# The residual kept in four PSUM accumulators through eight experts, with a twelfth pair of weight slots

### What is the reference?

```
logits = (h @ w_router).astype(float32)
top_vals, top_idx = lax.top_k(logits, 2)
combine = sum(one_hot(top_idx, 8) * softmax(top_vals)[..., None], axis=-2)
for e in range(8):
    y = y + combine[..., e:e+1] * ((silu(h @ w_gate[e]) * (h @ w_up[e])) @ w_down[e])
x = x + y
return rms_norm(x, g_final)
```

### What was edited?

All four `A` banks hold the residual from before expert 0 to the end (`hold`), and each expert's output is added there by its spread (`spread_outputs`); `add_outputs` and `last_spread` go. The weight of a token is put on the gated values (`weight_of`, `gated_slots`) and no longer on the output. Gate and up have one bank each (`GATE`, `UP`, the former `T`), so a group waits until the group before has been read out of them (`gate_bank_free`, `up_bank_free`). The normalized rows move (`rows_of`), and the space of `xs` and `xn` becomes a twelfth pair of slots from the thirteenth load on. Large experts take tiles of 64 and 32 columns in place of 32 alone, with fewer partial sums to add. The first gather covers 64 columns and goes block by block; the matrix that spreads an expert's output is turned in its group 1; the last expert's loads keep the plain order; the last piece of the output is sent by ScalarE's queue.

```
-        HELD = [T[1], A[1], A[3], T[0]]
+        HELD = A
+        GATE, UP = T
-            + [o_own])]
+            + [o_own, o_xs])]
+                elif pair == X_PAIR:
+                    sp.wait_ge(rows_ready, NB)
+                    sp.wait_ge(half_out, 2)
+                if g == X_AT:
+                    order.insert(0, X_PAIR)
...
             def wide_sums(e, j, u):
-                gate, up = A[j % 2], A[2 + j % 2]
                 act.wait_ge(unit_used, u + 3)
-                nc.scalar.activation(pT[QUARTER:2 * QUARTER, 0, :], gate[3 * QUARTER:, :], ACT.Copy).then_inc(wide_out, 1)
+                act.wait_ge(slots_turned, EG * e + j)
+                nc.scalar.activation(one_av[SMALL:WIDE], GATE[WIDE:, :], ACT.Copy).then_inc(halves_out, 1)
+                act.wait_ge(ff_ready[1], EG * e + j)
+                nc.scalar.activation(one_sg[:WIDE], GATE[:WIDE, :], ACT.Silu).then_inc(silu_done[1], 1)
                 act.wait_ge(unit_used, u + 4)
...
+                nc.scalar.activation(one_av[:SMALL], UP[SMALL:, :], ACT.Copy).then_inc(halves_out, 1)
...
+            def gated_slots(e, j, w):
+                dve.wait_ge(silu_done[1], EG * e + j + 1)
...
+                nc.vector.scalar_tensor_tensor(one_av[:w], one_av[:w], weight_of[:w], one_sg[:w], ALU.mult, ALU.mult
+                                               ).then_inc(ff_ready[1], 1)
+                turn_gated(e, j)
...
             def wide_gated(e, j):
...
+                dve.wait_ge(halves_out, copies(e, j, 2))
+                done(nc.vector.tensor_tensor(one_av[:SMALL], UP[:SMALL, :], one_av[:SMALL], ALU.add))
                 settle()
+                gated_slots(e, j, WIDE)
...
-            stir(6)
+            for b, h in ((1, 1), (1, 0)):
+                hold(b, h)
...
+            def gather_first():
+                w = slots_of(0)
+                for b in range(NB):
+                    pe.wait_ge(rows_ready, b + 1)
+                    pe.wait_ge(picked, b + 1)
+                    for k in range(KD):
...
+            def wide_pair(e, u, h):
...
+                for r in range(4):
+                    both(GATE, 0, r, wg, r == 0, r == 3)
+                    third(2, r, wg, r == 0, r == 3)
+                    last = third(3, r, wu, r == 0, r == 3)
+                last.then_inc(unit_used, 1)
+                for r in range(2):
+                    both(UP, 0, r, wu, r == 0, r == 1)
+                    last = both(UP, 1, 2 + r, wu, r == 0, r == 1)
+                last.then_inc(unit_used, 1)
...
+            def gate_bank_free(e, j):
+                if j:
+                    pe.wait_ge(silu_done[1], EG * e + j)
+
+            def up_bank_free(e, j):
+                if j:
+                    pe.wait_ge(ff_ready[1], EG * e + j)
+                else:
+                    pe.wait_ge(he_hi, tokens_before(e) + 8)
+
+            def downs(e, j):
+                if j:
+                    down(e, j)
+                if j == EG - 1:
+                    for i in range(2):
+                        gather_next(i, e + 1)
+                    down(e, EG)
...
             def wide_expert(e):
...
+                for j in range(EG):
                     u = group_unit(e, j)
+                    gate_bank_free(e, j)
+                    up_bank_free(e, j)
+                    wide_pair(e, u, 0)
                     between_halves(e, j)
+                    wide_pair(e, u + 2, 1)
+                    downs(e, j)
```

More of the change, by code:

```diff
@@ L264, in trunk @@
         pT = place("pT", [P, 2, N], F32)
-        halves = place("halves", [P, 2, N], F32, o_pT)
+        rows_of = place("rows_of", [P, NB, D], F32, o_sx)
+        gout = place("gout", [P, NB, D], F32, o_sx)
+        one_high = place("one_high", [P, N], F32R, o_o)
+        one_low = place("one_low", [P, N], F32R, o_o + 2048)
         o_cst = used[0]
@@ L292, in trunk @@
[L292 to L311, removed]
+        def table(at, name, shape, dt=F32):
+            size = 4
+            for n in shape[1:]:
+                size *= n
+            at[0] += (size + 31) // 32 * 32
+            return place(name, shape, dt, at[0] - (size + 31) // 32 * 32)
@@ new lines, in trunk @@
+        short, kept, late = [o_pj + 8192], [o_krt], [o_own]
+        lg = table(short, "lg", [P, NB, NE])
+        above = table(short, "above", [P, NB, NE, NE])
+        ties = table(short, "ties", [P, NB, NE, NE])
+        rank = table(short, "rank", [P, NB, NE])
+        mask = table(short, "mask", [P, NB, NE])
+        lmax = table(short, "lmax", [P, NB])
+        pe8 = table(short, "pe8", [P, NB, NE])
+        psum8 = table(short, "psum8", [P, NB])
+        most = table(short, "most", [P, 1])
@@ new lines, in trunk @@
+        outdone = table(short, "outdone", [P, NE, NE])
+        taken = table(short, "taken", [P, NE, NE])
+        key, small, excess, order = (table(short, f"turn_{n}", [P, NE]) for n in ("key", "small", "excess", "order"))
+        comb = table(kept, "comb", [P, NB, NE])
+        pos = table(kept, "pos", [P, NB, NE])
+        place_of, room, is_next = (table(kept, f"turn_{n}", [P, NE]) for n in ("place", "room", "is_next"))
+        turn_pos, turn_comb = (table(kept, f"turn_{n}", [P, NB, NE]) for n in ("pos", "comb"))
@@ new lines, in trunk @@
+        expert_at = table(kept, "expert_at", [P, NE], I32)
+        flag = table(kept, "flag", [P, 1], I32)
+        next_pos = table(kept, "next_pos", [P, NB])
+        next_comb = table(kept, "next_comb", [P, NB])
+        assert kept[0] <= o_krt + 512 and short[0] <= o_pj + 8192 + 3072
+        posc = table(late, "posc", [P, NB])
+        combc = table(late, "combc", [P, NB])
+        past = table(late, "past", [P, NB, AGAIN, NE])
+        comb_again = table(late, "comb_again", [P, NB, AGAIN, NE])
@@ L574, in trunk, with in_turn, copies, small_groups @@
         OUT = [DN, A[2:]]
-        COUNTS = [A[2]] + DN
+        COUNTS = DN + A[:1]
         def activated(e, j):
-            return aTs[:, j % 3] if e == NE - 1 else aTf[:, j % 2]
+            return aTf[:, j % 2]
+        def in_turn(e):
+            return e in (0, NE - 1)
         def is_small(e):
             return e in SMALL_AT
-        def in_turn(e):
-            return e in (0, NE - 1)
         def slots_of(e):
             return SMALL if is_small(e) else WIDE
[L593 to L599, removed]
+        def copies(e, j, i):
+            return 2 * (EG * e + j) + i
+        def small_groups(e, j):
+            return EG * SMALL_AT.index(e) + j
+        def tokens_before(e):
+            return 9 * e
         def turned_bank(j):
@@ L1026, in tokens_in @@
                 w = slots_of(e)
+                if e and i == 0:
+                    act.wait_ge(ff_ready[1], EG * e)
+                    nc.scalar.activation(weight_of[:w], bank[:w, P - 1:P], ACT.Copy).then_inc(he_hi, 1)
                 for kk in range(4):
@@ L1061, in wide_sums @@
[L1061 to L1066, removed]
@@ L1068, in output_high @@
-            def output_high(e, h):
-                act.wait_ge(unit_used, UM + (e + 1) * EU)
-                act.wait_ge(spread_full, 4 * e + 2 * h)
-                nc.scalar.activation(oe_high[:], DN[h][:], ACT.Copy).then_inc(oe_hi, 1)
+                nc.scalar.activation(one_av[:SMALL], UP[SMALL:, :], ACT.Copy).then_inc(halves_out, 1)
+            def output_high(e, h):
+                if e == NE - 1 and h == 0:
+                    act.wait_ge(half_out, 3)
+                else:
+                    act.wait_ge(unit_used, UM + (e + 1) * EU)
+                last_half = e == NE - 1 and h == 1
+                if not last_half:
+                    act.wait_ge(spread_full, 4 * e + 2 * h)
+                nc.scalar.activation((one_high if last_half else oe_high)[:], DN[h][:], ACT.Copy).then_inc(oe_hi, 1)
@@ L1080, in expert @@
                         output_high(e - 1, 1)
+                    if e == 0 and j == 0:
+                        act.wait_ge(cw_T, 1)
+                        nc.scalar.activation(weight_of[:SMALL], DN[1][:SMALL, 0:1], ACT.Copy).then_inc(cw_out, 1)
+                    if j == 1:
+                        act.wait_ge(picks_turned, e + 1)
+                        act.wait_ge(spread_full, 4 * e)
+                        for v in range(1 if is_small(e) else 2):
+                            nc.scalar.activation(slots_of_tokens[v][:], DN[0][:, v * SEQ:(v + 1) * SEQ], ACT.Copy
+                                                 ).then_inc(picks_out, 1)
                     if j < EG and is_small(e):
@@ L1084, in expert @@
                         wide_sums(e, j, u)
[L1085 to L1098, removed]
+                    if following and j == EG:
+                        for i in range(2):
+                            tokens_in(i, e + 1, T[i])
+                if not following:
                     nc.scalar.activation(st[:, 14:15], eps[:], ACT.Sqrt)
-                    act.wait_ge(unit_used, UM + NE * EU)
```

(258 more changed lines are left out.)

137 lines of the change are left out of this document (40 added, 97 removed).

### Where does the old version spend its time?

One profiled execution on the slowest core, in us unless ns is written; L12 is line 12 of the kernel. 1 busy time (PEld: TensorE's weight loads), 2 busy tenths in 40 slices (PEclk: granted clock), 3 DMA queues, 4 the chain that ended last, 5 costly groups with the idle time before them and its releaser, 6 DMA issues.

```text
span 1336.5 us, 20758 instructions
## 1 busy us (share of the span) xinstructions
PE 1316.1 (98%) x8610; PEld 712.3 (53%) x8610; DVE 676.7 (51%) x1353; ACT 457.7 (34%) x773; POOL 3.6 (0%) x9
## 2 busy tenths in 40 slices
PE   9999999999999999999999999999999999999987
PEld 7887888888888778333333333333333333333322
DVE  5768765554757775444343553342433443433533
ACT  6565564443555564312121212111212212112112
POOL 0000000000000000000000000000000000000000
PEclk9999999999999999999999999999999999999999
DMA  9742555544575368999999999999999999999995
GB/s 350 273 142 98 189 187 189 189 157 158 183 266 179 120 253 352 417 429 426 426 427 426 427 427 428 427 425 427 427 426 427 427 427 429 425 426 428 427 425 213
DMA packets 68531, 444.46 MB, mean 333 GB/s; under 512 B 4648, under 2 KB 10296, under 8 KB 46928
## 3 DMA queue, kind: packets, MB, share of 16 engines
q1 hardware_dynamic: 66832, 440.36, 81.7%
q10 hardware_dynamic: 1296, 2.12, 0.5%
q0 software_dynamic: 304, 0.60, 0.1%
HBM read 442.01 MB, written 1.05 MB: 332 GB/s over the span
## 4 chain that ended last, share of the span: by engine, by line
PE 88%; DMA 4%; DVE 3%; ACT 2%; issue 1%; SPq 0%; ACTq 0%; DVEq 0%
PE A L553 22%; PE A L548 13%; PE DN L553 11%; PE A L542 7%; PE A L544 7%; PE A L543 7%; PE DN L548 6%; DMA pair<-in_moe_w_down 3%; PE T L2237 2%; PE DN L542 2%; PE DN L544 2%; PE DN L543 2%; DMA xs<-in_x 1%; PE A L1998 1%; PE T L544 1%
## 5 line engine op out<-in xcount | busy, mean ns | idle before, releaser
L553 PE MATMUL A<-pair,heTf 128*32 128x512 f32 x2688 | 295.3, 592 | 0.0
L517 DVE TENSOR_TENSOR parts<-raw,parts 128x2048 fp32r<-128x2048 f32 (+3 forms) x83 | 180.1, 2174 | 97.8 <-ACT parts L510 97.8
L548 PE MATMUL A<-pair,heTf 128*64 128x512 f32 x448 | 199.1, 594 | 4.7 <-DMA pair<-in_moe_w_in 4.5
L549 PE MATMUL A<-pair,heTf 128*64 128x512 f32 x448 | 199.2, 594 | 0.0
L553 PEld LDWEIGHTS A<-pair,heTf 128*32 128x32 f32 x2688 | 86.1, 110 | 197.4 <-issue 197.4
L510 ACT ACTIVATE parts<-raw 128x2048 fp32r<-128x2048 f32 (+3 forms) x83 | 150.7, 1821 | 106.9 <-PE A L544 56.5
L542 PE MATMUL A<-parts,hTh 128*128 128x512 f32 (+2 forms) x432 | 167.7, 388 | 1.6 <-DVE parts L1212 0.9
L544 PE MATMUL A<-parts,hTl 128*128 128x512 f32 (+2 forms) x432 | 163.6, 379 | 0.0
L543 PE MATMUL A<-parts,hTh 128*128 128x512 f32 (+2 forms) x432 | 163.6, 379 | 0.0
L1680 DVE STREAM_TRANSPOSE aTf<-one_av 32x128 f32<-32x128 f32 x504 | 152.2, 302 | 11.5
L553 PE MATMUL DN<-pair,aTf 128*32 128x512 f32 x1344 | 149.5, 593 | 0.0
(11 more groups left out here) (359 smaller groups left out, 1460.4 us busy)
## 6 DMA issues: line engine op xcount, KB each, us to landing
pair<-in_moe_w_in SPq DMA_DIRECT2D x112, 2048.0 KB, 31.9
pair<-in_moe_w_down SPq DMA_DIRECT2D x55, 2048.0 KB, 32.8
raw<-in_w_in SPq DMA_DIRECT2D x22, 1024.0 KB, 6.5
raw<-in_dense_w_down SPq DMA_DIRECT2D x11, 1024.0 KB, 5.0
raw<-in_dense_w_gate SPq DMA_DIRECT2D x10, 1024.0 KB, 5.1
raw<-in_dense_w_up SPq DMA_DIRECT2D x10, 1024.0 KB, 5.0
raw<-in_w_out SPq DMA_DIRECT2D x8, 1024.0 KB, 5.3
raw<-in_w_br_mla SPq DMA_DIRECT2D x4, 1024.0 KB, 5.1
```

The costliest lines, as they stand in the source:

```text
L517: nc.vector.tensor_tensor(lo[:, :n], raw_of(u)[:, :n], hi[:, :n].bitcast(F32), ALU.subtract).then_inc(lo_done, 1)
L548: nc.tensor.matmul(o[:SMALL], even, w_even, start=start, stop=stop)
L549: return nc.tensor.matmul(o[SMALL:], odd, w_odd, start=start, stop=stop)
L553: return nc.tensor.matmul(o[at * QUARTER:(at + 1) * QUARTER], tokens, w, start=start, stop=stop, tile_position=(0, at * QUARTER))
```

### How fast was the old version?

| what | value |
|---|---|
| time, median of 3 | 1338.5 us (1338.26 to 1339.14) |
| the profiled execution: time, span | 1338.32 us, 1336.5 us |
| TensorE products busy | 1316.1 us (98%) |
| VectorE busy | 676.7 us (51%) |
| ScalarE busy | 457.7 us (34%) |
| DMA | 444.46 MB, mean 333 GB/s |
| granted TensorE clock, mean of the span | 0.998 |

### What was expected?

The weight stream was taken as the bound, with TensorE nearly bound; its terms, -1.9 + 8.5 + 2 + 1.8 - 3 = +7.4 us, met 7.1 us of slack. Forecast: 1338.0 us, 8 in 10 between 1335.0 and 1342.5.

### What happened to the run time?

The kernel now needs 19.6% more time.

The changed kernel takes 1601.8 us (median of 4, 1600.36 to 1602.17), before 1338.4 us: ratio 1.196, 95% interval 1.195 to 1.198. It is 263 us slower; forecast was no change.

The account below looks back on a forecast made before the run.

Parts of the forecast that it names:

- the 64 and 32 tiles keep the number of rounds: Large experts' gate and up products: mixing tiles of 64 and 32 columns leaves the number of rounds unchanged; no cost given.
- The DMA engines stay full: Expert stage: the weight stream bounds it, with DMA engines full (share 1.01, 428 GB/s) to the last weights.
- TensorE has 7.1 us to give away: Late expert stage: TensorE idles 3.5 us from 1250 and about 3.6 us before 1328.35, slack before it sets the end.
- The twelfth pair is worth nothing: Weight slots: a twelfth pair adds lead, not bandwidth, so gains nothing for a stream already full.
- One pair of banks stops TensorE about 2.1 us after the first group of each large expert, 8.5 us in all: Four large experts: copy, add and multiply before a bank is free, uncovered after each first group; +8.5 us for TensorE.
- Expert 0 takes about 2 us more for its first Silu and 1.8 us for two residual products: Expert 0: TensorE gains about 2 us for the first Silu and some 1.8 us for two residual products.
- The shorter gather starts expert 0 1.9 us earlier: First gather: 64 columns should halve its 3.81 us, about -1.9 us for TensorE and -1 us for the stream.
- The tail gets 0.6 us shorter: Tail: the 1.06 us residual product goes, a 0.68 us subtraction comes, spreads get shorter; about -0.6 us.
- Nearly nothing is left for the end: Kernel's end: TensorE's added +7.4 us against 7.1 us of slack, so nearly nothing reaches the end.
- the 1343 us that the prediction gave for small stalls in all 56 groups: Strongest rival: other groups stall 0.1 us in each of 56, TensorE ends at about 1343 us; slower overall had 0.32.

### Why was the prediction wrong?

The main cause: in a large expert the change alternates stationary tiles of 64 and of 32 columns, and TensorE did not run these two sizes side by side. The trace shows a 64-column product, then the 32-column pair 1.00 us later, then the next 64-column product 0.98 us later, while in the kernel before two equal tiles start 0.01 us apart (537.27 and 537.28 us). A group of 512 columns takes 24.75 us in place of 15.45; over the 28 groups of the large experts that is 260 us. With this undone alone, each 64-column product as two of 32, the kernel took 1342.6 us in place of 1601.8: 259 of the 263 us.

The step that failed is the sentence that the 64 and 32 tiles keep the number of rounds, a round being one product's time in which up to 128 columns of tiles work at once. It put this term at nothing, without a row: 64 + 32 + 32 make 128 columns, and 6 rounds for half of a group's gate and up products hold only if the three run together. The trace of before showed tiles of 64 beside 64 and 32 beside 32, never one beside the other. They make 10 rounds, with a loss at each change of size. Putting equal sizes next to each other in the order, every product kept, took 1559.0 us and so saved 42.8 us, or 0.13 us for each change avoided. So about 2.4 of a group's 9.30 us are changes (by extrapolation from 12 changes to 18) and 6.9 us lost company (8 rounds of 0.86 us). The Trainium skill has a rule on this, in "TensorEngine Tiling (Array Packing)", section "Key Properties": changing the tiling mode, as against the tile, drains the TensorE. This trace agrees: after each change of size the next product starts only 0.98 to 1.00 us after the one before, where a round of equal tiles takes 0.86 us.

Other points, in order:

- *The DMA engines stay full.* False in the changed kernel, where they fell to 231 GB/s in one window of 100 us; true with 32-column tiles throughout (425 to 428 GB/s up to 1300 us).
- *TensorE has 7.1 us to give away.* About right, and 260 were taken. The trace of before has 7.2 us of TensorE's waits for weights (4.5 and 2.7). The working was off in one part: its row gives 3.1 us of idle ahead of 1328.35 us, not 3.6 (11.8 less the 8.65 us after that time); the waits for weights after 1300 us are 3.8.
- *The twelfth pair is worth nothing.* The time bears it out: 1342.0 us without it and 1342.6 with it, with 32-column tiles throughout. The reason given, a stream that is already full, is not shown, because TensorE set the end in both; without the pair 1.7 MB more were left to move after 1300 us.
- *One pair of banks stops TensorE about 2.1 us after the first group of each large expert, 8.5 us in all.* The trace shows four waits of 9.0 us together, in the changed kernel and with 32-column tiles throughout. It names no releaser, but the first of them ends at 640.88 us, 0.10 us after the multiply that empties the up bank (640.03 and 0.75 us). Mechanism and size were right.
- *Expert 0 takes about 2 us more for its first Silu and 1.8 us for two residual products.* Right in sum: with 32-column tiles throughout it took 80.6 us from its first product to the next expert's, before 76.9, so 3.7 us more.
- *The shorter gather starts expert 0 1.9 us earlier.* Wrong: with 64 columns in place of 128 it took 3.77 us against 3.81. Its 32 stationary loads of 128x128 took 3.65 us and did not shrink with the columns that stream.
- *The tail gets 0.6 us shorter.* The residual product between the last down products is gone, but with 32-column tiles throughout the last group's transposition makes TensorE wait 1.5 us there: from the last 16 rounds of down products on, the kernel took 19.9 us to the end of the span, before 19.2. So it got 0.6 us longer.
- *Nearly nothing is left for the end.* With 32-column tiles throughout 4.1 us remain (ratio 1.0018 to 1.0043). That is near the 1343 us that the prediction gave for small stalls in all 56 groups, but not by that way: the trace has no such stalls. Read from the traces, the weights are through as early as before and TensorE sets the end: it idled 0.4 us from 1250 to 1300 us, against 3.5 before, and its last down product starts 3.9 us later. The missing gather gain of 1.9 us and a wait of 1.5 us for the last group's transposition, which the trace of before does not have, are likely part of it. No run took these apart.

### What carries over to other kernels?

Columns that add up to 128 did not make products run side by side here: the tiles had to be of the same size, and each change of size cost in addition, so such a mix is counted as separate rounds for each size. When a trace has no row in which two forms stand next to each other, give that term a price of its own (here: all unlike products one after the other, 10 rounds against 6) before a sum is trusted. On a kernel in which two resources are both nearly full, look up how much the second has to spare; here it was 7 us of 1338, and a loss of 9 us a group was paid almost in full. And a run can test what one resource is worth only where that resource sets the time: the twelfth pair was tested where TensorE did.

### What did the runs show of the hardware?

Stationary tiles of 64 and of 32 columns on TensorE (128 rows, float32, 512 columns streaming): no overlap, and 0.13 us for a change of size. Two 32-column tiles alone take 0.89 us a round (3.56 us for four, with the change of size that follows), as long as one 64-column tile (3.57 us for four); four 32-column tiles side by side take 0.86 us a round (10.30 us for 12). A gather of 32 instructions with 128x128 stationary tiles took 3.77 us with 64 streamed columns and 3.81 us with 128.
